# By-token order for a stage's last products, with the first transposes of the next norm among them, in a two-block transformer kernel

**Trace summary.** How to read it: one execution, slowest core, us unless ns; L and a number is a source line. 1 busy time by engine, 2 the same in 40 slices (tenths; PEclk the granted TensorE clock), 3 DMA queues, 4 the chain that set the end, 5 groups by cost and what they waited for, 6 DMA issues and landing times.

```text
span 2795.0 us, 40208 instructions
## 1 busy us (share of the span) xinstructions
PE 2629.0 (94%) x16530; PEld 1945.1 (70%) x16530; DVE 1275.6 (46%) x2342; ACT 1054.6 (38%) x1743; POOL 73.7 (3%) x30
## 2 busy tenths in 40 slices
PE   8999999999999999999899999999988999998996
PEld 8989988898998988899788744343346864443433
DVE  5565655656656564665677641111117553111112
ACT  4444653444444465344557531111114442111111
POOL 0001000100100100010010000000000000000000
PEclk9999999999999999999999999999999999999999
DMA  9637634465464842546443299999996149999997
GB/s 304 226 119 200 195 106 158 167 203 181 166 209 112 238 141 77 195 152 208 133 145 130 94 363 421 420 421 421 421 413 203 46 193 374 420 421 421 421 421 292
DMA packets 315221, 695.30 MB, mean 249 GB/s; under 512 B 58208, under 2 KB 243296, under 8 KB 265888
## 3 DMA queue, kind: packets, MB, share of 16 engines
q1 hardware_dynamic: 311856, 682.03, 66.2%
q10 hardware_dynamic: 3184, 10.69, 1.2%
HBM read 691.58 MB, written 1.08 MB: 248 GB/s over the span
## 4 chain that ended last, share of the span: by engine, by line
PE 63%; DMA 20%; DVE 9%; ACT 6%; issue 2%; SPq 0%; ACTq 0%; DVEq 0%
PE ps L347 23%; PE ps L2910 8%; DMA ring<-in_moe_w_gate 8%; PE ps L932 8%; DMA slots_over_xT<-in_moe_w_gate 6%; DMA moe_slots<-in_moe_w_gate 6%; PE ps L1880 3%; PE ps L2960 3%; DVE weight_parts L271 3%; PE ps L1920 3%; PE ps L382 3%; PE ps L423 2%; ACT weight_parts L260 2%; PE ps L2846 1%; PE ps L358 1%
## 5 line engine op out<-in xcount | busy, mean ns | idle before, releaser
L347 PE MATMUL ps<-xT_upper,weight_parts 128*128 128x256 f32 x4400 | 800.8, 285 | 14.1 <-DVE arena L2521 9.0
L271 DVE TENSOR_TENSOR weight_parts<-ring,weight_parts 128x1024 fp32r<-128x1024 f32 x464 | 587.4, 1270 | 479.6 <-ACT weight_parts L260 479.1
L347 PEld LDWEIGHTS ps<-xT_upper,weight_parts 128*128 128x128 f32 x4400 | 680.7, 189 | 30.6 <-DVE arena L2521 10.3
L260 ACT ACTIVATE weight_parts<-ring 128x1024 fp32r<-128x1024 f32 x464 | 487.6, 1055 | 519.5 <-PE ps L347 306.1
L347 PE MATMUL ps<-xT_lower,weight_parts 128*128 128x256 f32 (+1 forms) x2200 | 619.2, 282 | 0.4 <-DVE xT_lower L1165 0.4
L347 PEld LDWEIGHTS ps<-xT_lower,weight_parts 128*128 128x128 f32 (+1 forms) x2200 | 415.6, 189 | 1.1 <-DVE xT_lower L1165 0.9
L2910 PE MATMUL ps<-ring,bias_tiles 128*64 128x512 f32 x1024 | 242.6, 597 | 23.6 <-DMA ring<-in_moe_w_gate 13.1
L3199 DVE TENSOR_TENSOR arena<-ps,arena 128x512 f32<-128x512 f32 x32 | 22.1, 692 | 468.1 <-ACT arena L3074 468.1
L3074 ACT ACTIVATE arena<-ps 128x512 f32<-128x512 f32 x32 | 19.2, 599 | 490.4 <-PE ps L2910 490.4
L932 PE MATMUL ps<-weight_parts,hidden_upper 128*128 128x512 f32 x640 | 198.3, 391 | 5.0 <-DVE hidden_lower L1047 5.0
L2910 PEld LDWEIGHTS ps<-ring,bias_tiles 128*64 128x64 f32 x1024 | 78.0, 137 | 179.0 <-issue 130.8
(11 more groups left out here) (374 smaller groups left out, 3334.7 us busy)
## 6 DMA issues: line engine op xcount, KB each, us to landing
ring<-in_ffn_w SPq DMA_DIRECT2D x132, 1024.0 KB, 5.2
ring<-in_moe_w_up SPq DMA_DIRECT2D x64, 1024.0 KB, 26.2
ring<-in_moe_w_gate SPq DMA_DIRECT2D x64, 1024.0 KB, 26.0
ring<-in_moe_w_down SPq DMA_DIRECT2D x64, 1024.0 KB, 26.8
moe_slots<-in_moe_w_up SPq DMA_DIRECT2D x48, 1024.0 KB, 26.4
moe_slots<-in_moe_w_down SPq DMA_DIRECT2D x40, 1024.0 KB, 25.9
slots_over_xT<-in_moe_w_gate SPq DMA_DIRECT2D x32, 1024.0 KB, 27.0
moe_slots<-in_moe_w_gate SPq DMA_DIRECT2D x32, 1024.0 KB, 26.0
```

The costliest lines, as they stand in the source:

```text
L260: act.activation(self.part(n, 0), cut(self.stream.slot(pos)), ACT.Copy).then_inc(self.upper_done, 1)
L271: dve.tensor_tensor(self.part(n, 1), cut(self.stream.slot(pos)), self.part(n, 0).bitcast(F32), ALU.subtract).then_inc(self.split if beside ...
L347: m = pe.matmul(out[0:rows, :], w[of_w][:, k, :], c.xTp[of_x][:, k, :], start=(at == 0), stop=(at == len(steps) - 1))
```

**Old kernel.**

| what | before |
|---|---|
| median of 3 runs | 2792.43 us (2792.03 to 2796.68) |
| the profiled execution | 2796.82 us, span 2795.0 us |
| TensorE products busy | 2629.0 us, 94% of the span |
| VectorE busy | 1275.6 us, 46% |
| ScalarE busy | 1054.6 us, 38% |
| granted TensorE clock, mean | 0.985 |
| the chain that ended last | PE 63%, DMA 20%, DVE 9%, ACT 6%, issue 2% |

**Task.**

```python
def _swiglu(x, w1, w2):                      # w1: 1024 x 5632, w2: 2816 x 1024
    gt, up = jnp.split(x @ w1, 2, axis=-1)
    return (jax.nn.silu(gt) * up) @ w2

def first_block(x, ...):
    for l in range(DEPTH):                   # DEPTH = 2
        x = _layer_norm(DN_ALPHA * x + 0.5 * _swiglu(x, ffn1_w1[l], ffn1_w2[l]), ln1_g[l], ln1_b[l])
        mix = _token_mix(x, w_in[l], ...)    # three kinds of attention; ends in merged @ w_out
        x = _layer_norm(DN_ALPHA * x + mix, ln2_g[l], ln2_b[l])
        x = _layer_norm(DN_ALPHA * x + 0.5 * _swiglu(x, ffn2_w1[l], ffn2_w2[l]), ln3_g[l], ln3_b[l])
    return x

def second_block(x, ...):
    for i in range(DEPTH):
        mix = _ssd_mixer(x, ...) if i % 2 == 0 else _dilated_attention_mixer(x, ...)
        x = _layer_norm_2(DEEPNORM_ALPHA * x + mix, ln_g[i, 0], ln_b[i, 0])
        ffn = _hierarchical_moe(x, ...)      # 32 experts, hidden 512
        x = _layer_norm_2(DEEPNORM_ALPHA * x + ffn, ln_g[i, 1], ln_b[i, 1])
    return x
```

**Change tried.** The last four units of a stage go pair by pair instead of the last two: the last two chunks of a feed-forward, and k = 4 to 7 of the token mix's last product. Where a stage with early products follows, the eight transposes of the norm's first token half are made inside the last pair, after its first three products, and no longer in the norm; the matmuls on zeros around them, which the norm issued, are gone there. For this the fourth of the last units has a place of its own outside the ring ("held" or "over_values"), the next stage's first four units all lie beside the ring and are split one by one during the stage's end, and three units instead of two are split at the norm's end. In the norm VectorE scales the first token half before it adds up the second, and TensorE makes three of the four early units, the transposes of the second half, and then the fourth. The wait for the constants moves from the norms to the first feed-forward, small buffers move within the arena, and the expert stage's second product runs both halves of the features over its first two weight pieces before the last two.

```diff
-BESIDE_AT = {"mix": 0, "ffn": 3584, "gates": GATES_AT}
+BESIDE_AT = {"after_hidden": (3584, FIRST), "after_merged": (5632, FIRST), "held": (11776, 1)}
+LAST_UNITS = 4
...
 def first_units(c, pieces, beside):
-    return depth_units(c, pieces[0], (beside, beside)) + depth_units(c, pieces[1], (beside, None))
+    return [n for pos in pieces for n in depth_units(c, pos, (beside, beside))]
...
+        pieces = [sides(n) for n in (last - 1, last)]
+        downs = [s.add(row_piece(w2, n * CHUNK)) for n in (last - 1, last)]
+        self.units += columns(*pieces[0]) + columns(*pieces[1])
+        self.last = row_units(c, downs[0], ("held", None)) + rows(downs[1])
+        self.units += self.last
...
+    early = dict(zip((55, 56, 57, 58, 60), [plan.last[0]] + list(following)))
...
-            for n in range(CHUNKS - 1):
+            for n in range(CHUNKS - 2):
...
-            for half in range(2):
-                hidden(CHUNKS - 1, half)
+            for n in (CHUNKS - 2, CHUNKS - 1):
+                for half in range(2):
+                    hidden(n, half)
             for t, side in LAST_PARTS:
-                for half in range(2):
-                    mm = down(CHUNKS - 1, half, t, (side,))
+                for n in (CHUNKS - 2, CHUNKS - 1):
+                    for half in range(2):
+                        mm = down(n, half, t, (side,))
+                        if following and (t, side, n, half) == TURN_AFTER_FFN:
+                            turned_rows(c, pe, 0)
...
-                if i < len(U) - 2:
+                if i < len(U) - LAST_UNITS:
                     c.units.upper(act, c.units.after(n_))
-                if i == len(U) - 6:
-                    for n in following[0:2]:
-                        c.units.upper(act, n)
-                if i == len(U) - 4:
-                    for n in following[2:]:
-                        c.units.upper(act, n)
+                if i in early:
+                    c.units.upper(act, early[i])
...
+TURN_AFTER_FFN = (1, 1, D_FF // CHUNK - 2, 0)
+TURN_AFTER_MIX = (1, 1, 4)
+
+def turned_rows(c, pe, t):
+    for k in range(KT):
+        if k % 4 == 0:
+            ready = (c.x_last, c.x_new)[k // 4]
+            pe.wait_ge(ready.sem, ready.at(t + 1))
+        m = pe.transpose(c.ps[:, 4 + 2 * t + k // 4, (k % 4) * P:(k % 4 + 1) * P],
+                         c.x[:, t, k * P:(k + 1) * P], c.ident[:, :])
+        if k % 4 == 3:
+            m.then_inc(c.xT_ps.sem, c.xT_ps.one())
...
-        dve.wait_ge(c.const_landed.sem, 16 * CONSTANTS)
...
-            summed(1, 0)
             scales(0)
             normed(0)
+            summed(1, 0)
             spread_of(1, 0)
+            raw_last(0)
+            lower_part(0, 0)
             summed(1, 1)
-            raw_last(0)
             spread_of(1, 1)
-            lower_part(0, 0)
+            lower_part(0, 1)
             scales(1)
             normed(1)
-            lower_part(0, 1)
...
         if first:
-            keep_clock(c, pe, CLOCK_ROWS[0])
-            turned_rows(0)
-            keep_clock(c, pe, CLOCK_ROWS[1])
-            for i in range(2):
+            for i in range(FIRST - 1):
                 first(pe, 0, i, IN_NORM)
-            turned_rows(1)
-            for i in range(2, FIRST):
-                m = first(pe, 0, i, IN_NORM)
-            m.then_inc(c.first_rows.sem, c.first_rows.one())
+            turned_rows(c, pe, 1)
+            first(pe, 0, FIRST - 1, IN_NORM).then_inc(c.first_rows.sem, c.first_rows.one())
...
+    early = ((plan.out[4],), following[0:1], following[1:2], following[2:4])
...
-                for t in range(TT if k < 6 else 0):
+                for t in range(TT if k < 4 else 0):
...
             for t, half in LAST_PARTS:
-                for k in (6, 7):
+                for k in range(4, 8):
                     m = row_products(c, pe, plan.out[k], m_parts, k, t, 7, (half,))
...
+                    if (t, half, k) == TURN_AFTER_MIX:
+                        turned_rows(c, pe, 0)
...
-            for k, n in enumerate(plan.out[0:6]):
+            for n, beside in zip(plan.out[0:4], early):
                 c.units.upper(act, c.units.after(n))
-                if 2 <= k < 2 + len(following):
-                    c.units.upper(act, following[k - 2])
+                for u in beside:
+                    c.units.upper(act, u)
...
-                    for half in range(2):
-                        for kk in range(4):
-                            for e in range(2):
-                                q = 8 + 2 * (kk // 2) + e
...
+                    for deep in range(2):
+                        for half in range(2):
+                            for kk in (2 * deep, 2 * deep + 1):
+                                for e in range(2):
+                                    q = 8 + 2 * deep + e
...
+                            if deep == 1 and half == 0:
+                                mm.then_inc(K.y0_ps, 1)
```

More of the change, by code:

```diff
@@ L49 @@
 FIRST = 4
-BESIDE = 3
-GATES_AT = 6820
-BESIDE_AT = {"mix": 0, "ffn": 3584, "gates": GATES_AT}
-LATE_AT = 9728
-MIDDLE_AT = 4096
+BESIDE_AT = {"after_hidden": (3584, FIRST), "after_merged": (5632, FIRST), "held": (11776, 1)}
+RAW_AFTER_FFN, RAW_AFTER_MIX = (1024, 0), (2048, 0)
+LAST_UNITS = 4
 ARENA = 13856
@@ L199, in __init__ @@
         self.n_beside = 0
+        self.n_named = {}
         self.order = []
@@ L206, in add @@
         n = len(self.all)
+        if beside is not None:
+            self.n_named[beside] = self.n_named.get(beside, 0) + 1
+            beside = (beside, self.n_named[beside] - 1)
         self.all.append((pos, cut, shape, beside))
@@ L230, in room @@
             return self.parts[:, self.order[n] % UNITS, :, :]
-        return self.beside[beside][:, self.order[n] % BESIDE, :, :]
+        name, index = beside
+        return self.beside[name][:, index % self.beside[name].shape[1], :, :]
     def part(self, n, which):
@@ L313, in first_units, with row_units @@
 def first_units(c, pieces, beside):
-    return depth_units(c, pieces[0], (beside, beside)) + depth_units(c, pieces[1], (beside, None))
-def row_units(c, pos):
-    return [c.units.add(pos, *row_unit(j), last=(j == 1)) for j in range(2)]
+    return [n for pos in pieces for n in depth_units(c, pos, (beside, beside))]
+def row_units(c, pos, beside=(None, None)):
+    return [c.units.add(pos, *row_unit(j), last=(j == 1), beside=beside[j]) for j in range(2)]
 PARTS = ((0, 0), (1, 0), (0, 1))
@@ L555, in __init__ @@
         self.norm = sb("norm_params", [P, 2, D])
+        with ExitStack() as scope:
+            scope.enter_context(nc.sbuf_tensor("before_unit_over_values", [P, 17 * S], F32))
+            over_values = scope.enter_context(nc.sbuf_tensor("unit_over_values", [P, 1, 2, UNIT], F32R))
         self.E = sb("bias_tiles", [P, 17 * 384])
@@ L632, in __init__ @@
         ctx.callback(self.close_units)
-        for name, at in BESIDE_AT.items():
+        for name, (at, places) in BESIDE_AT.items():
             with ExitStack() as scope:
[L635 to L638, removed]
+                scope.enter_context(nc.sbuf_tensor(f"before_units_{name}", [P, at], F32))
+                self.units.beside[name] = scope.enter_context(nc.sbuf_tensor(f"units_{name}", [P, places, 2, UNIT], F32R))
+        self.units.beside["over_values"] = over_values
+        self.raw_at = RAW_AFTER_FFN
         self.open_arena()
@@ L659, in close_arena, with xT_raw @@
         self.lent += 1
-    @property
-    def xT_raw(self):
-        return self.arena[:, self.raw_at:self.raw_at + KT * S].rearrange("p (k n) -> p k n", k=KT)
+    def xT_raw(self, t):
+        return self.arena[:, self.raw_at[t]:self.raw_at[t] + KT * P].rearrange("p (k n) -> p k n", k=KT)
     @contextmanager
@@ L850, in __init__ @@
         self.units = self.first + columns(*pieces[1]) + rows(downs[0]) + rows(downs[1])
-        for n in range(2, D_FF // CHUNK):
+        last = D_FF // CHUNK - 1
+        for n in range(2, last - 1):
             gate, up = sides(n)
@@ L854, in __init__, with ffn_stage @@
             self.units += columns(gate, up) + rows(down)
+        pieces = [sides(n) for n in (last - 1, last)]
[3 more added lines that the diff above has]
+        self.units += self.last
         self.end = len(s.loads)
     def hidden(self, n, half, side):
-        return self.units[(4 if n == 1 else 6 * n) + 2 * half + side]
+        first = {1: 4, D_FF // CHUNK - 1: 6 * n - 2}
+        return self.units[first.get(n, 6 * n) + 2 * half + side]
     def down(self, n, half):
+        last = D_FF // CHUNK - 1
+        if n >= last - 1:
+            return self.last[2 * (n - last + 1) + half]
         return self.units[(8 + 2 * n if n < 2 else 6 * n + 4) + half]
-def ffn_stage(c, plan, load_norm, at, load_first=None, ahead=False, following=()):
+def ffn_stage(c, plan, load_norm, load_first=None, ahead=False, following=()):
     ps, s, block = c.ps, c.stream, c.block
@@ L887, in ffn_stage, with parts_of @@
```

(104 more changed lines are left out.)

3 lines of the change are left out of this document (removed).

**Forecast.** TensorE was taken to set the first block's pace, loads the expert loop's. Gains of 12 us over five stage ends and 1 us at the last feed-forward led from 2792 us to 2780 us, between 2772 and 2788.

**After the run.** New time over old: 0.9891, so faster.

| what | before | after |
|---|---|---|
| median | 2794.55 us (4 runs, 2792.03 to 2799.4) | 2768.07 us (4 runs, 2763.86 to 2769.74) |
| ratio, 95% interval | | 0.9891 (0.9873 to 0.991) |
| span of the profiled execution | 2795.0 us | 2765.4 us |
| TensorE products busy | 2629.0 us, 94% | 2616.2 us, 95% |
| granted TensorE clock, mean | 0.985 | 0.987 |

By the medians the kernel became 26.5 us faster, or 0.9%; by the ratio it is 1.1%.

A forecast was written before the change was run, and what follows sets the result against it.

The forecast's parts named there:

- the new order of the last products: First block's stage ends: products due anyway fill TensorE's gaps, gaining about 2.3 us per feed-forward end, 2.4 us per mix end.
- The new waits that were allowed for: At the first block's stage ends: 0.9 us before the transposes, 1.0 us (0.5 after a mix) for a split, perhaps 0.8 us.
- the ring's last unit: At stage ends: split only after the last hidden products, so TensorE waits 1.0 us, or 0.5 us after a mix.
- late parts of the split inputs: At stage ends: late lower parts for the early products and for the second half cost perhaps 0.8 us.
- The step that failed first: At stage ends: second pair's sum to transposes took 4.3 us; TensorE reaches them after an estimated 3.4 us, waiting 0.9 us.
- The step that failed second: In the expert loop: it is bound by its loads, so its new order should move nothing.

**Why the gain was twice the forecast.**

The gain came from three parts of similar size, and the forecast had priced only the first. Each was run alone against the kernel before: the new order of the last products gained 12.2 us (ratio 0.9956), the wait for the constants taken out of the norms 11.0 us (0.9963), and the expert loop's new order 10.1 us by the medians and 9.0 us by the ratio (0.9968). The product of the three ratios is 0.9887; the whole change measured 0.9891. In microseconds by the medians the parts add up to 33.3, more than the 26.5 of the whole, so single microseconds should not be read out of them: the interval of each part's ratio reaches 3 to 4 us to either side.

The traces add up more closely. Against the kernel before, the five stage ends with early products gained 18.0 us in the changed kernel, 12.3 us with the new order of the last products alone and 5.7 us with the moved wait alone. With 0.6 us at the last feed-forward, 1.6 us at three norms of the second block and 4.0 us in the two expert stages, 24.2 us are accounted for, of 29.6 us between the two profiled executions.

**The new order of the last products was sized rightly.** The forecast gave 2.3 us for each of three feed-forward ends, 2.4 us for each of two token mix ends and 1 us for the last feed-forward, 13 us in all. With this part alone the kernel gained 12.2 us. In its trace, set against the kernel before instruction by instruction on ScalarE and VectorE, the shift across the five ends was 2.1, 2.6, 3.0, 2.0 and 2.6 us, and 0.6 us at the last feed-forward. The new waits that were allowed for came out as forecast too. TensorE was to wait 0.9 us ahead of the transposes that now stand inside the last pair, and it waited 0.94 us when the norms kept their wait for the constants; it was to wait 1.0 us for the ring's last unit, and waited 0.94 us; and 0.8 us for late parts of the split inputs, which came to 0.70 us at the first feed-forward's end.

**The step that failed first: from the second pair's sum to the transposes was taken as a fixed 4.3 us, and the moved wait was given no term at all.** At the first feed-forward's end the stretch was 4.31 us in the kernel before and 4.30 us in the changed kernel with its wait put back, but 3.20 us in the changed kernel. No idle time of ScalarE ahead of the square root is put down to that wait; all of it goes to the variance. What it did was to hold something else back. The timeline of the kernel before at the first feed-forward's end:

```profile
199.91 0.21 DVE L1177 BATCH_NORM_AGGREGATE tiny<-tiny 128x2 f32<-128x12 f32 x1
...
200.19 1.28 ACT L1251 ACT_TABLE_LOAD   x1 [4.71 <-DVE tiny L1177]
...
201.49 0.30 ACT L1251 ACTIVATE tiny<-tiny 128x1 f32<-128x1 f32 x1
```

ScalarE idles 4.71 us, then loads a table for 1.28 us, and only then takes the square root. The trace records the semaphore that each instruction waits for. In this kernel the table load carries the wait for the variance and the square root the one for the constants. With the constants' wait gone from the norm, the square root carries the variance's wait and the load none, so the load runs as soon as ScalarE is free. It is the same load in both kernels, as the view of the square root's line shows, first before, then after (duration in ns as least, median, most; first and last start in us):

```profile
L1251 ACT ACT_TABLE_LOAD  x9: 1283/1283/1283, 200.2 to 2783.2; - x9
```

```profile
L1287 ACT ACT_TABLE_LOAD  x9: 1283/1283/1283, 188.7 to 2750.1; - x9
```

Nine loads of 1,283 ns before, nine of 1,283 ns after: the work is unchanged, only its place in the chain. Moving the wait alone shifted the five stage ends by 1.0 to 1.3 us each, 5.7 us together, the last feed-forward's by 0.8 us, and the three norms of the second block that load the table by 0.8, 0.6 and 0.2 us. In the changed kernel it takes away the 0.94 us wait, which the waits of TensorE show over the whole run with the wait in the norms:

```profile
PE ps L1092 <- DVE x_rows L1215: 4.6, 5, 0.9
```

(total us, times, longest). The changed kernel has no such line; what its TensorE still waits for at the ends is this:

```profile
PE ps L949 <- DVE weight_parts L274: 3.6, 4, 0.9
...
PE ps L385 <- ACT xT_upper L1320: 2.6, 5, 0.5
```

The page "ScalarE: Activation LUTs" of the Trainium skill (section "What ACT_TABLE_LOAD costs") gives about 1,283 ns for a load, and the trace agrees with its 1,283 ns. The same section adds a drain of about 1,380 ns to every switch to a different set. The changed kernel's rows show none ahead of the load, as ScalarE's last split ends at 188.68 and the load starts at 188.69; behind it ScalarE idles for the variance there, but in the kernel before the load ends at 201.47 and the square root starts at 201.49. Where ScalarE waits on neither side of a load, 1.31 us lie between the end of the instruction before it and the start of the one behind it, in both kernels. The measurement decides: no drain of that size shows here.

**The step that failed second: the expert loop was called bound by its loads, so that its order moves nothing.** The expert stages became 2.0 us shorter each, 4.0 us together: 454.5 us instead of 456.5 us from the first product to the last, between the changed kernel and the same with the old loop. Over all eight traces the stages lasted 455.6 to 458.4 us in the old order and 454.5 to 455.9 us in the new. In the stage's first 30 us the DMA engines moved 345 GB/s in the old order and 357 GB/s in the new, because a load needs a free place and the new order is done with the first two weight pieces after eight products instead of twelve. The 12 GB/s over 30 us are 0.36 MB, which at 420 GB/s is 0.9 us that the rest of the stage starts earlier. At the end, 4.9 us of products follow the last landing instead of 5.4 us, since the last two pieces are needed later. These two make 1.4 us of the 2.0; the rest was not traced.

**What stays open.** The expert loop alone gained 9.0 us while its stages became 4 us shorter, and the moved wait alone gained 11.0 us while the norms give 8.1 us in the traces. The clock bears on the rest. Its mean was 0.981 to 0.986 in the twelve runs of the kernel before that stood beside the expert loop's, and 0.985 to 0.988 in the seven of the new order; 0.984 to 0.987 in the kernel before beside the moved wait's runs, and 0.985 to 0.987 with the wait moved. By estimate a difference of 0.003 is worth up to 8 us of 2,790. The profiled executions show where such time lies, in windows at the start of the second expert stage, first of the kernel before, then of the changed one:

```profile
2311.00:2315.00 4.00, 4.00 (x8) 1.93 (x9) 3.56 (x12) 0.00 (x0) 0.00 (x0) 0.50 1.03 426
2315.00:2319.00 4.00, 4.00 (x21) 4.00 (x20) 0.24 (x1) 0.46 (x2) 0.00 (x0) 0.50 1.01 420
2319.00:2323.00 4.00, 4.00 (x19) 3.27 (x20) 3.93 (x6) 1.99 (x7) 0.00 (x0) 0.50 0.56 233
```

```profile
2288.00:2292.00 4.00, 4.00 (x14) 2.25 (x14) 3.30 (x12) 0.00 (x0) 0.00 (x0) 0.67 1.02 422
2292.00:2296.00 4.00, 4.00 (x33) 3.20 (x33) 2.77 (x5) 2.61 (x8) 0.00 (x0) 1.00 1.02 426
```

The eighth column is the granted clock, 0.50 being 1.2 GHz. The kernel before ran 13.7 us at that level, the changed one 3.4 us, and this stretch was 4.9 us shorter. A second execution of the kernel before had 6.8 us there, so the length varies between executions of one kernel. Yet it goes with the wait: in the five traces of kernels with the wait in the norms it was 6.8 or 13.7 us, in the three without it 3.4 us each time. With one or two traces of a kernel this is an association; that the shorter chains make the clock fall for less time was not shown.

**What to carry to other kernels.**

Ask of every wait that an edit moves not only whether it is ever unfulfilled, but what stands behind it in the engine's stream: a second wait on an instruction can push a load or a set-up that needs no data into the chain of the first. Look in the timeline for an engine that idles and then does work that depends on nothing; that work, here a load of 1.28 us that cost 0.2 to 1.3 us at each of nine norms, can be had by moving a wait that costs nothing itself. And "bound by its loads" is to be read window by window: the expert stages here, whose queues were not full in their first 30 us, still gained from giving buffers back earlier.

**What the runs showed of the hardware.**

TensorE's clock fell to its lower level for 3.4, 6.8, 13.7 or 17.1 us at the start of an expert stage, and the length differed between executions of one and the same kernel, 13.7 and 6.8 us for the kernel before. In the window from 2305 to 2311 us of the kernel before, just ahead of its 13.7 us, TensorE had been busy for 2.15 of 6.00 us; the changed kernel had the same 2.15 of 6.00 us ahead of its 3.4 us.
